# A streaming-encoder block on eight cores: the retention gate moved to the eviction, pooling input built without the shift, and branch weights given a place of their own

**Profile.** How to read it: one execution, slowest core, us unless ns; L and a number is a source line. 1 busy time by engine, 2 the same in 40 slices (tenths; PEclk the granted TensorE clock), 3 DMA queues, 4 the chain that set the end, 5 groups by cost and what they waited for, 6 DMA issues and landing times.

```text
span 996.5 us, 13894 instructions; the slowest of 8 cores (981.2 to 996.5 us)
## 1 busy us (share of the span) xinstructions
PE 886.8 (89%) x4930; PEld 427.2 (43%) x4930; DVE 429.9 (43%) x830; ACT 377.3 (38%) x700; POOL 125.3 (13%) x106
## 2 busy tenths in 40 slices
PE   1168997878877999989999999999999999999996
PEld 1134544544443444434444444444444444444443
DVE  1446125776773444445564541534234332433222
ACT  3234334454454335567454332333323332323111
POOL 3034023654451000000000000000000000000000
PEclk9999998998998999999999999999999999999999
DMA  9969958660009832955229997320032102310021
GB/s 200 192 149 174 142 72 128 103 111 13 1 2 175 121 64 64 178 160 120 93 87 164 198 192 162 106 64 1 22 116 72 46 1 81 98 55 1 1 85 64
DMA packets 52884, 96.62 MB, mean 97 GB/s; under 512 B 2624, under 2 KB 34768, under 8 KB 52816
## 3 DMA queue, kind: packets, MB, share of 16 engines
q0 software_dynamic: 37520, 42.99, 31.1%
q1 hardware_dynamic: 15296, 52.74, 16.3%
HBM read 121.93 MB, written 16.79 MB: 139 GB/s over the span
## 4 chain that ended last, share of the span: by engine, by line
PE 74%; DMA 11%; DVE 6%; ACT 4%; issue 3%; POOL 1%; another core or an unknown queue 1%; DVEq 0%; ACTq 0%; SPq 0%; POOLq 0%
PE ps L794 22%; PE ps L830 17%; PE ps L551 11%; PE ps L726 9%; PE ps L748 5%; PE ps L737 5%; DMA ada_s<-ada_w 4%; PE ps L814 3%; DVE on L1183 2%; PE ps L540 2%; DMA adaA<-ada_w 2%; DMA wbr_s<-w_br 1%; DMA stE<-x1d 1%; DMA x1d<-xs 1%; DMA xs<-x1d 1%
## 5 line engine op out<-in xcount | busy, mean ns | idle before, releaser
L830 PE MATMUL ps<-w,hidden 128*128 128x512 bf16 x896 | 195.2, 379 | 0.9 <-DVE tmp L1227 0.9
L794 PE MATMUL ps<-h2T,w 128*128 128x512 bf16 x768 | 166.3, 379 | 0.0
L1287 DVE TENSOR_TENSOR hidden<-relu 128x512 bf16<-128x512 f32 x128 | 87.8, 691 | 108.0 <-ACT relu L1024 108.0
L830 PEld LDWEIGHTS ps<-w,hidden 128*128 128x128 bf16 x896 | 87.3, 98 | 104.9 <-issue 1.1
L1024 ACT ACTIVATE relu<-ps 128x512 f32<-128x512 f32 x128 | 76.5, 598 | 137.4 <-PE ps L794 123.6
L794 PEld LDWEIGHTS ps<-h2T,w 128*128 128x128 bf16 x768 | 75.1, 98 | 90.6
L953 ACT ACTIVATE junk<-ps 128x1024 bf16<-128x1024 f32 x32 | 32.8, 1025 | 183.5 <-PE ps L830 116.7
L1222 DVE RECIPROCAL stat<-stat 128x1 f32<-128x1 f32 x32 | 5.2, 163 | 192.3 <-ACT stat L956 192.3
L726 PE MATMUL ps<-hT,gate_b 128*128 128x512 bf16 x256 | 61.4, 383 | 3.6 <-DVE esc L1253 3.6
L981 ACT ACTIVATE esc<-ps,cc 128x512 f32<-128x512 f32 x64 | 42.4, 688 | 57.5 <-PE ps L726 57.3
L726 PE MATMUL ps<-hT,gate_a 128*128 128x512 bf16 x256 | 62.2, 387 | 0.4 <-DVE esc L1253 0.4
(11 more groups left out here) (164 smaller groups left out, 1054.3 us busy)
## 6 DMA issues: line engine op xcount, KB each, us to landing
w<-w_ff POOLq DMA_DIRECT2D x16, 1024.0 KB, 16.6
xs<-x1d SPq DMA_DIRECT2D x24, 512.0 KB, 5.2
xf<-x SPq DMA_DIRECT2D x16, 512.0 KB, 7.3
xs<-x SPq DMA_DIRECT2D x16, 512.0 KB, 4.0
x1d<-xs SPq DMA_DIRECT2D x16, 512.0 KB, 4.1
out<-xs SPq DMA_DIRECT2D x16, 512.0 KB, 3.0
ada_s<-ada_w POOLq DMA_DIRECT2D x4, 1024.0 KB, 30.7
adaA<-ada_w POOLq DMA_DIRECT2D x4, 1024.0 KB, 12.0
```

Source lines behind the costliest of these rows:

```text
L794: ins = eng.matmul(ps[:, 4 + f % 2, :], lhsT=w1[s_][:, k, fo:fo + 128], rhs=h_t[:, k, :], start=k == 0, stop=k == 7)
L830: ins = eng.matmul(ps[:, yb + half, :], lhsT=hidden[:, f, tl * 128:(tl + 1) * 128], rhs=w2[s_][:, f % 4, half * 512:(half + 1) * 512], sta ...
L1287: eng.tensor_tensor(out=hidden[:, f, :], in0=relu_sc[min(b, 1)][f % 2][:], in1=relu_sc[min(b, 1)][f % 2][:], op=ALU.mult).then_inc(sem["dv ...
```

**Old kernel.**

| what | value |
|---|---|
| time, median of 3 runs | 998.43 us (995.55 to 998.55) |
| profiled execution, its own time | 998.07 us |
| its span, slowest core (the others from 981.2 us) | 996.5 us |
| TensorE (PE) busy | 886.8 us, 89% |
| VectorE (DVE) / ScalarE (ACT) / GpSimd (POOL) busy | 429.9 / 377.3 / 125.3 us |
| PE busy from 400 us to the end | 582.78 of 596 us |
| multiply with the gate (line 1183), 16 times, share of the chain that ended last | 2% |
| PE idle ahead of the first matmul with wbr_s (line 737) | 3.9 us |
| slab of ada_w in the loop, issue to landing | 12.0 us (adaA), 11.6 us (adaB) |

**Computes.**

```python
def reference(x, c, positions, ...):
    mod = silu(c) @ ada_w + ada_b
    sh_m, sc_m, gt_m, sh_f, sc_f, gt_f = split(mod, 6)       # one value per channel each
    h = rmsnorm(x, mix_pre_g) * (1.0 + sc_m) + sh_m          # scale, then shift
    u_pool, q, k, v, g_ret, gate_logits = split(h @ w_in)    # 512 x5, then 2048
    y_pool = pool_branch(u_pool, pool_w, pool_scale) @ w_branch_pool
    y_ret  = retention(q, k, v, g_ret, positions) @ w_branch_ret
    gates = sigmoid(gate_logits + b_branch_gate)
    x = x + gt_m * rmsnorm((gates[0] * y_pool + gates[1] * y_ret) @ w_out, mix_post_g)
    h = rmsnorm(x, ffn_pre_g) * (1.0 + sc_f) + sh_f
    return x + gt_f * rmsnorm(square(relu(h @ w_ff1)) @ w_ff2, ffn_post_g)

# pool_branch: per channel, mean over the last 2, 4, 8 or 16 tokens minus the token itself
#              (a constant added to every token cancels), then a 128x128 map per group
# retention:   rope(q), rope(k), chunk-causal scores with decay, running state,
#              o = per-head normalised output;  returns silu(g_ret) * o
```

**Patch.** Six things are done at once. (1) The shift vector is left out of the input of the u projection, for which a block of hT is scaled into a buffer of its own, hTa; hT itself gets scale and shift later, ahead of the g projection. Of the four first ada_w slabs, two are loaded ahead of u_s, and the other two between x tiles. (2) The remaining x tiles run up to eight ahead on ScalarE instead of five, and the sine and cosine tables are made after the u stage. (3) g is projected with channels on partitions, so silu(g) is stored transposed as sgT. (4) The gate's product leaves the loop's `on` tile and is done where the turned output is evicted from PSUM. (5) wbr_s gets its own place and is loaded in iteration 6 of the loop; on, maskT and Rst move, and the arena grows from 208 to 215 KB. (6) One w_ff1 slab lies where v_s was and is loaded after the last v projection.

```diff
@@ SyncE: x and constants
-            q.wait_ge(sem["ada2"], 16)
+            q.wait_ge(sem["ada1"], 16)
+            eng.dma_start(out=cb[:, 128:CB_N], in_=cb_d[:, 128:CB_N]).then_inc(sem["cb"], 16)
             for t in range(4, NT):
                 x_load(t)
@@ GpSimd: loads
-            for sl in (2, 3, 0, 1):
-                ada_load(sl)
+            ada_load(2)
+            ada_load(3)
             load(u_s, slab(win_d, 0), "u")
             for t in range(8):
                 normed(t)
+            ada_load(0)
+            for t in range(8, 10):
+                normed(t)
+            ada_load(1)
+            for t in range(10, 12):
+                normed(t)
             load(g_s, slab(win_d, 2048), "g")
-            for t in range(8, 12):
+            for t in range(12, NT):
                 normed(t)
...
+                    eng.dma_start(out=wbr_s[:].rearrange("p (c a) n -> p c (a n)", a=2),
+                                  in_=wbr_d.rearrange("(c p) n -> p c n", p=128)).then_inc(sem["wbr"], 16)
-            q.wait_ge(sem["pe_v"], NT)
-            eng.dma_start(out=wbr_s[:].rearrange("p (c a) n -> p c (a n)", a=2),
-                          in_=wbr_d.rearrange("(c p) n -> p c n", p=128)).then_inc(sem["wbr"], 16)
...
-            q.wait_ge(sem["pe_oT"], NT)
+            q.wait_ge(sem["pe_v"], NT)
             w1_load(7)
@@ TensorE
             for t in range(NT):
-                q.wait_ge(sem["dve_h"], t // 4 + 1)
+                q.wait_ge(sem["dve_u"], t // 4 + 1)
-                proj(u_s, t, t % 2).then_inc(sem["pe_u"], 1)
+                for k in range(8):
+                    ins = eng.matmul(ps[:, t % 2, :], lhsT=hTa[t // 4 % 2][:, k, (t % 4) * 128:(t % 4 + 1) * 128],
+                                     rhs=u_s[:, k, :], start=k == 0, stop=k == 7)
+                ins.then_inc(sem["pe_u"], 1)
+                if t in (11, 13):
+                    q.wait_ge(sem["dve_mod"], 1)
+                    ada_slab(t // 2 - 5, 7)
...
-                proj(g_s, t, bank).then_inc(sem["pe_g"], 1)
+                for k in range(8):
+                    ins = eng.matmul(ps[:, bank, :], lhsT=g_s[:, k, (t % 4) * 128:(t % 4 + 1) * 128], rhs=hT[:, t // 4, k, :],
+                                     start=k == 0, stop=k == 7)
+                ins.then_inc(sem["pe_g"], 1)
...
             def back_T(T, bank):
-                q.wait_ge(sem["dve_sg"], T + 1)
+                q.wait_ge(sem["act_on"], T + 1)
@@ VectorE
+            def scaled(b):
+                q.wait_ge(sem["dve_hT"], 4 * b + 4)
+                if b >= 2:
+                    q.wait_ge(sem["pe_u"], 4 * b - 4)
+                for c in range(8):
+                    ins = eng.tensor_scalar(out=hTa[b % 2][:, c, :], in0=hT[:, b, c, :], scalar1=am[:, c:c + 1],
+                                            scalar2=None, op0=ALU.mult)
+                ins.then_inc(sem["dve_u"], 1)
...
-            def gated(T):
-                q.wait_ge(sem["act_on"], T + 1)
-                eng.tensor_tensor(out=on[T % 3][:], in0=on[T % 3][:], in1=sg[:, T, :], op=ALU.mult).then_inc(sem["dve_sg"], 1)
...
             def out_evac(T, bank):
                 q.wait_ge(sem["pe_oT"], T + 1)
-                eng.tensor_copy(out=retoutT[:, T // 4, :, (T % 4) * 128:(T % 4 + 1) * 128],
-                                in_=heads(psb(bank)[:, 0:512])).then_inc(sem["dve_ro"], 1)
+                eng.tensor_tensor(out=retoutT[:, T // 4, :, (T % 4) * 128:(T % 4 + 1) * 128], in0=heads(psb(bank)[:, 0:512]),
+                                  in1=sgT[:, :, T * 128:(T + 1) * 128], op=ALU.mult).then_inc(sem["dve_ro"], 1)
```

More of the change, by code:

```diff
@@ L88 @@
 SEMS = (
-    "cc cb cf tabs poolw u g q k v ada0 ada1 ada2 ada3 adaA adaB xl0 xl1 xl2 xl3 scb eps "
-    "act_sq act_rt dve_rs pool_xn pe_hT dve_hT pe_ada dve_mod dve_am dve_h dve_tab act_sin dve_pw "
+    "cc idb cb cf tabs poolw u g q k v ada0 ada1 ada2 ada3 adaA adaB xl0 xl1 xl2 xl3 scb eps "
+    "act_sq act_rt dve_rs pool_xn pe_hT dve_hT pe_ada dve_mod dve_am dve_u dve_h dve_tab act_sin dve_pw "
     "pe_u act_u pe_pool dve_pl pe_g act_sg "
     "pe_qk dve_rope pool_rope pe_qkT act_qkT act_mod pe_v act_v pe_s dve_s pe_o pe_kv act_kv pool_S pool_R "
-    "dve_bn act_gsq dve_gn act_on dve_sg pe_oT dve_ro dve_fin pe_fin act_crow pe_fold act_fold "
+    "dve_bn act_gsq dve_gn act_on pe_oT dve_ro dve_fin pe_fin act_crow pe_fold act_fold "
     "pe_gate pe_br pe_y pe_h2 pe_f1 act_esc act_ysq act_yrt act_relu act_h2 act_fsq act_frt "
@@ L128, in build @@
     with es:
-        ARENA = 208 * KB
+        ARENA = 215 * KB
         es.enter_context(nc.sbuf_tensor("arena", [128, ARENA], U8))
@@ L186, in build @@
         MB = 46 * KB
-        scr = at("scr_t", MB, [128, NT, 64], F32)
-        sg = at("sg", MB, [128, NT, 512], BF16)
+        scr = at("scr_t", 14 * KB, [128, NT, 64], F32)
+        sgT = at("sgT", MB, [128, 4, S_TOK], BF16)
+        hTa = [at(f"hTa{i}", MB + i * 8 * KB, [128, 8, 512], BF16) for i in range(2)]
         mergedT = at("mergedT", MB, [128, 2, 8, 512], BF16)
@@ L209, in build @@
         esc = [at(f"esc{i}", W1B + 48 * KB + i * 2 * KB, [128, 512], F32) for i in range(4)]
-        on = [at(f"on{i}", W1B + 58 * KB + i * KB, [128, 512], BF16) for i in range(3)]
-        maskT = at("maskT", W1B + 61 * KB, [128, 512], F32)
-        w1 = [at(f"w1_{i}", W1B + i * 8 * KB, [128, 8, 512], BF16) for i in range(8)]
+        on = [at(f"on{i}", 208 * KB + i * KB, [128, 512], BF16) for i in range(3)]
+        maskT = at("maskT", 211 * KB, [128, 512], F32)
+        w1 = [at(f"w1_{i}", W1B + i * 8 * KB if i < 7 else 190 * KB, [128, 8, 512], BF16) for i in range(8)]
         W2B = 142 * KB
@@ L221, in build @@
         gate_b = [at(f"gate_b{i}", W2B + 32 * KB + i * 8 * KB, [128, 8, 512], BF16) for i in range(2)]
-        wbr_s = at("wbr_s", W2B + 48 * KB, [128, 8, 512], BF16)
+        wbr_s = at("wbr_s", W1B + 56 * KB, [128, 8, 512], BF16)
         wbp_s = at("wbp_s", W2B + 56 * KB, [128, 8, 512], BF16)
         w2 = [at(f"w2_{i}", (W2B + i * 8 * KB) if i < 4 else (MB + (i - 4) * 8 * KB), [128, 4, D], BF16) for i in range(8)]
-        hidden = at("hidden", W2B + 32 * KB, [128, 32, 512], BF16)
+        hidden = [at(f"hidden{i}", (174 + 8 * i if i != 2 else 134) * KB, [128, 8, 512], BF16) for i in range(4)]
         junk = at("junk", 206 * KB, [128, D], BF16)
         kvc = at("kvc", 206 * KB, [128, 512], F32)
-        Rst = at("Rst", W1B + 56 * KB, [128, 512], F32)
+        Rst = at("Rst", 213 * KB, [128, 512], F32)
         ps = es.enter_context(nc.psum_tensor("ps", [128, 8, 512], F32))
@@ L243, in build @@
         XN0 = [xn[0], xn[1], xnE[0], xnE[1]]
-        TAFTER = {0: (4,), 1: (5,), 2: (6, 7), 4: (8,), 5: (9,), 6: (10, 11), 8: (12,), 9: (13,), 10: (14, 15)}
+        TAFTER = {0: (4, 5), 1: (6, 7), 4: (8, 9), 5: (10, 11), 8: (12, 13), 9: (14, 15)}
         W2ORDER = (0, 2, 4, 1, 3, 6, 5, 7)
@@ L294, in sp_program @@
             eng.dma_start(out=cc[:], in_=cc_d).then_inc(sem["cc"], 16)
[L295 to L300, removed]
+            eng.dma_start(out=cb[:, 0:128], in_=cb_d[:, 0:128]).then_inc(sem["idb"], 16)
+            for t in range(4):
+                x_load(t)
             eng.dma_start(out=cf[:], in_=cf_d).then_inc(sem["cf"], 16)
             eng.dma_start(out=pos_i[:], in_=pos_d).then_inc(sem["cf"], 16)
-            eng.dma_start(out=poolT[:], in_=poolw_d).then_inc(sem["poolw"], 16)
-            eng.dma_start(out=ct[:], in_=ct_d).then_inc(sem["tabs"], 16)
-            eng.dma_start(out=maskT[:], in_=mask_d).then_inc(sem["tabs"], 16)
-            q.wait_ge(sem["ada2"], 16)
+            q.wait_ge(sem["ada1"], 16)
+            eng.dma_start(out=cb[:, 128:CB_N], in_=cb_d[:, 128:CB_N]).then_inc(sem["cb"], 16)
+            eng.dma_start(out=cb2[:], in_=cb2_d).then_inc(sem["cb"], 16)
             for t in range(4, NT):
                 x_load(t)
+                if t == 9:
+                    eng.dma_start(out=poolT[:], in_=poolw_d).then_inc(sem["poolw"], 16)
+                    eng.dma_start(out=ct[:], in_=ct_d).then_inc(sem["tabs"], 16)
+                    eng.dma_start(out=maskT[:], in_=mask_d).then_inc(sem["tabs"], 16)
             q.wait_ge(sem["act_crow"], 1)
@@ L423, in pool_program @@
                 normed(t)
+            ada_load(0)
[4 more added lines that the diff above has]
+                normed(t)
             load(g_s, slab(win_d, 2048), "g")
-            for t in range(8, 12):
+            for t in range(12, NT):
                 normed(t)
             load(q_s, slab(win_d, 512), "q")
-            for t in range(12, NT):
-                normed(t)
             load(k_s, slab(win_d, 1024), "k")
@@ L441, in state @@
                 q.wait_ge(sem["pe_o"], T)
+                if T:
+                    q.wait_ge(sem["dve_gn"], 3 * T)
                 if T == 0:
@@ L569, in pool @@
                 ins.then_inc(sem["pe_pool"], 1)
-            q.wait_ge(sem["cb"], 32)
+            q.wait_ge(sem["idb"], 16)
```

(94 more changed lines are left out.)

**Forecast.** Ahead of 400 us TensorE was taken to wait for three things: early weights, the multiply with the gate, and wbr_s. Terms 16 + 16 + 4 - 1 = 35 us gave 963 us, range 949 to 979.

**Outcome.** New time over old: 0.9551, so faster.

The changed kernel takes 952.55 us (median of 4 runs, 951.23 to 953.49) against 997.32 us for the kernel before in the same comparison: ratio 0.9551, 95% interval 0.9529 to 0.9574, or 44.8 us less.

What follows compares the result with a forecast made beforehand.

Steps and rivals of the forecast that it cites:

- the multiply with the gate: Retention loop: TensorE's 13 waits for it, 19.9 us, go; 8 full iterations at 1.6 us and half the rest, 16 us.
- a steadier clock may add a little: Retention loop: possible extra gain beyond the 16 us counted for the gate waits; no size given.
- nothing waits for it directly: Loop: nothing waits directly for the eviction's product; VectorE gets nearly 2 us an iteration back.
- The product in the eviction: Loop, eviction of the turned output: the product costs VectorE a little more there; no size given.
- Iterations with an ada_w slab give only half: Loop iterations 3 to 7: a slab must land in each, taking 12 us, so shorter iterations soon wait for it.
- 16 us from the load order: Start: u stage begins about 18 us earlier; the loop's third ada_w load lands some 16 us earlier.
- The gap in the DMA work: DMA 0.21 busy from 120 to 140 us: closing about 15 us and small gaps before lets the third slab land earlier.
- 4 us from wbr_s: TensorE's wait for wbr_s, 3.9 us, goes; counted as 4 us.
- The tables made later: Ahead of the first rope: making the tables later costs about 1 us.
- From 400 us on nothing changes: Kernel from 400 us on: no change, so no gain or loss counted.
- The feared loss: Late shift slabs and g_s stall u and g stages beyond 18 us, loop gets slab waits: near 1003 us; slower 0.03.

**Why the prediction was right, and where a term was too small.**

The forecast was 963 us with a range of 949 to 979 us; measured were 952.55 us. The gain is 44.8 us where 35 us were summed up.

- **The main cause: the retention loop no longer waits for the multiply with the gate.** With the gate move alone the kernel takes 0.9799 of before, 20.1 us less, and with the gate put back into the changed kernel 23 to 26 us of the gain are lost (23 us by the medians, 26 us by the ratio 0.9809, with a wide interval of 0.9745 to 0.9872). This is the largest single part of the 44.8 us, with the load order (18 us) close behind. The prediction counted 16 us for it: about 1.6 us for each of eight iterations and half of that in those with a slab to load. The mechanism was right, and this term was too small.
- **What the term left out.** It priced only the wait. The rest was put down as "a steadier clock may add a little" and "nothing waits for it directly". Three runs split the 20.1 us. (1) With the old wait kept but filled with five matmuls, the kernel took 6.0 us less: behind the 1.67 us waits the granted clock had fallen to half (1.2 instead of 2.4 GHz) about every second time, and a q projection took 3.4 instead of 1.9 us. The stretch from 220 to 240 us showed a clock of 0.74 before. (2) With no wait, but a product of the same size still done on VectorE, it took 13.5 us less, 7.5 us beyond the filled wait. (3) Without that product it took 20.1 us less: the last 6.6 us are VectorE's time, at a price that is rather high, since the unread product took 2.1 us on average and the real one 1.87 us in the median. An iteration of the loop's second half went from 9.5 and 11.1 us in turn to 9.5, 8.9 and 7.9 us along these steps. So the clock was 6 us and not a little, and VectorE, once TensorE no longer waited for the product, was the next to bind.
- **The product in the eviction was expected to cost VectorE a little more. It does not:** 0.42 us, as the plain copy from PSUM had, while the product in the loop took 1.87 us in the median. In the kernel before the same instruction took 0.43 us at 304 us, with GpSimd idle, and 1.87 us at 254.9 us, where it ended 0.3 us behind a GpSimd sum that had run beside it. The Trainium skill, GPSIMD Engine Reference, Specifications, says that GpSimd's SBUF interfaces are shared with VectorE and contend with VectorE instructions that have two SBUF inputs. The traces agree: the product with both inputs in SBUF was held up, and in the kernel after the product with one input in PSUM took 0.42 us at 231.6 us, with a GpSimd sum running (230.36 to 232.71 us).
- **Iterations with an ada_w slab give only half: right in size.** From the loop's third slab to its seventh TensorE needs 39.1 us before and 36.0 us after (medians of the eight cores), where four full waits of 1.6 us would give 6.4 us. On the slowest cores (39.1 and 37.1 us) both reasons can be read: there were three waits for the multiply, of only 1.1 to 1.5 us, which went, and a new wait of 1.67 us for the seventh slab, with the v projection behind it at half clock (3.33 us).
- **16 us from the load order: right, slightly low.** Two slabs fewer ahead of u_s let the u stage begin 21.3 us earlier (18 were expected), and 18.1 us of it are left at the loop's third slab (medians of the eight cores; 21.7 and 14.6 us on the slowest), as that slab still waits for its turn behind all that was only moved back. The gap in the DMA work that was to be closed is closed: 0.21 busy from 120 to 140 us before, 0.76 from 100 to 118 us after. With all four slabs ahead of u_s again, and everything else as changed, the time rises by 18.2 us.
- **4 us from wbr_s: right.** Loaded late again, it costs 4.1 us (the intervals just touch). By the medians of the cores the stretch from the first branch gate matmul to the first one with wbr_s went from 11.5 to 6.7 us; the granted clock just behind it was 0.86 (312 to 322 us) before and 1.00 (272 to 282 us) after. The term hangs on the main cause: with the gate move alone TensorE waited 7.5 us for wbr_s instead of 3.9 us, as a loop that ends sooner does not make a load shorter that starts at its end.
- **The tables made later: 1 us was charged, and nothing was paid.** The first rope product comes 3.7 us behind the loop's first q matmul in both kernels (134.77 to 138.50 and 118.65 to 122.37 us).
- **"From 400 us on nothing changes": right.** From the first matmul with wbr_s to the end the median of the eight cores is 680.1 us before and 679.1 us after. On the slowest core of each trace it is 685.2 and 678.5 us, but these 7 us lie between cores and not between kernels: the longest wait of TensorE for VectorE in the second block of tokens, 3.6 us on the slowest core before and 0.8 us on the slowest core after, was 4.3 us on another core after.
- **The feared loss did not come.** Late shift slabs and g_s were to stall the u and g stages by more than was won. By the medians of the cores 21.3 us shrank to 19.1 us ahead of the g stage and 17.6 us ahead of the loop. The loop traded its wait for slab waits only in small part: the slowest core had one new one, of 1.67 us.

Against the sum of 35 us, then, the multiply gave 4 to 10 us more than its 16, the load order 2 us more than its 16, and the tables did not take their 1 us. The three parts, measured one by one, sum up to 20.1 + 18.2 + 4.1 = 42.4 of 44.8 us, within the intervals of the single ratios. They do not simply add: with the gate's part taken as what is lost by putting it back (23 to 26 us) the sum is 45 to 48 us, since the gate move alone lost some of its gain to the longer wait for wbr_s. The Trainium skill, TensorE: Matmul & The Clock Gate, A second HAM failure mode: psum-queue depth-cycling, tells of a kernel whose frequent small idle spells between groups of matmuls made the clock oscillate between its two levels. This loop agrees: waits of 0.5 and 1.7 us in each iteration, and the low clock gone from the later loop once the second one was filled.

**What to carry to other kernels.**

A short wait of TensorE that returns in each iteration should be priced with its consequences: look whether the matmuls behind it run at half clock in some iterations (here 6 us beyond the waits), and which engine binds once it is gone. Filling the wait with matmuls that nobody reads is a cheap way to price the clock alone. When a stage ahead of a load becomes shorter, the load's own wait grows, so the two should be changed together; and the weights that the first matmuls need should stand ahead in the queue of those that can wait.

**What the runs showed of the hardware.**

- A VectorE product of two bf16 inputs of 128x512 in SBUF took 415 ns at the shortest and 2374 ns at the longest in the kernel before (1870 ns in the median): 0.43 us where GpSimd was idle and 1.87 us where a GpSimd sum ran beside it. With one input in PSUM it took 418 to 425 ns in the kernel after, where GpSimd was as busy (11.3 of 20 us from 220 to 240 us, 9.8 before). All 16 products with the gate, first of the kernel before, then of the kernel after:

```profile
L1183 DVE TENSOR_TENSOR on<-on,sg x16: 415/1870/2374, 164.8 to 323.5; 128x512 bf16<-128x512 bf16 x16
L1229 DVE TENSOR_TENSOR retoutT<-ps,sgT x16: 418/424/425, 151.6 to 286.1; 128x512 bf16<-128x512 bf16 x16
```

- With the gate put back, TensorE waited 1.6 us on average (at most 1.9 us) for the multiply and 0.5 us for its masked scores in most iterations of the later loop, and the granted clock was 0.91 there. With the unread product it waited once in an iteration of 8.9 us, also 1.6 us, and the clock was 1.00. So one wait of this length per iteration did not lower it here. Filling the wait with 70 matmuls in all made the kernel 6.0 us faster.
